# One more TensorE product behind each of the first six levels of a chunked recurrence

**Trace summary.** One profiled execution on the slowest core, in us unless ns is written; L12 is line 12 of the kernel. 1 busy time (PEld: TensorE's weight loads), 2 busy tenths in 40 slices (PEclk: granted clock), 3 DMA queues, 4 the chain that ended last, 5 costly groups with the idle time before them and its releaser, 6 DMA issues. The chain is left out here.

```text
span 2373.3 us, 47274 instructions
## 1 busy us (share of the span) xinstructions
PE 2167.6 (91%) x17792; PEld 1695.0 (71%) x17792; DVE 1413.6 (60%) x2572; ACT 1092.8 (46%) x1700; POOL 872.3 (37%) x957
## 2 busy tenths in 40 slices
PE   7999899899867799999999899999999999999990
PEld 7666667679856799996555477777777777777760
DVE  4667455422186545544672467777777777777765
ACT  3355433322143333331220266676666666676652
POOL 0112311000142000000343257767776767677763
PEclk9999899899978899999999999999999999999995
DMA  4000333311000555441042489999999999999944
GB/s 154 14 1 1 135 118 134 103 54 45 31 25 2 192 176 177 148 131 60 28 153 96 156 280 319 303 309 323 304 298 318 313 308 327 302 310 314 290 148 169
DMA packets 104577, 419.42 MB, mean 177 GB/s; under 512 B 26278, under 2 KB 37606, under 8 KB 74502
## 3 DMA queue, kind: packets, MB, share of 16 engines
q1 hardware_dynamic: 64038, 320.69, 37.9%
q0 software_dynamic: 40144, 96.21, 15.7%
q10 hardware_dynamic: 288, 1.05, 0.1%
HBM read 374.69 MB, written 63.09 MB: 184 GB/s over the span
## 5 line engine op out<-in xcount | busy, mean ns | idle before, releaser
L2676 DVE TENSOR_TENSOR split<-mix,split 128x2048 fp32r<-128x2048 f32 x140 | 320.1, 2287 | 241.2 <-ACT split L2601 203.1
L2452 POOL DMA_INDIRECT y_rows<-mix x140 | 363.5, 2596 | 117.2 <-issue 86.9
L2529 PE MATMUL banks<-split 128*128 128x512 f32 x1680 | 402.7, 395 | 0.3 <-DVE split L2676 0.3
L2529 PEld LDWEIGHTS banks<-split 128*128 128x128 f32 x1680 | 310.4, 188 | 77.0 <-issue 14.4
L2601 ACT CAST split<-mix 128x2048 fp32r<-128x2048 f32 x140 | 266.9, 1908 | 0.0
L1990 POOL DMA_INDIRECT slot_table<-route x72 | 69.5, 966 | 465.8 <-DVE route L2228 446.2
L2550 PE MATMUL banks<-split 128*128 128x512 f32 x840 | 211.4, 401 | 4.7 <-DVE split L2705 4.7
L1777 PE MATMUL banks<-merge_split 128*128 128x368 f32 x1152 | 201.6, 332 | 4.5 <-DVE merge_split L1842 4.5
L1777 PEld LDWEIGHTS banks<-merge_split 128*128 128x128 f32 x1152 | 195.5, 190 | 5.1 <-DVE merge_split L1842 5.0
L2435 POOL DMA_INDIRECT hq<-x_rows,mix x136 | 149.7, 1100 | 82.9 <-POOL mix L2427 60.1
L2550 PEld LDWEIGHTS banks<-split 128*128 128x128 f32 x840 | 153.8, 190 | 34.9 <-issue 4.8
(11 more groups left out here) (401 smaller groups left out, 4023.5 us busy)
## 6 DMA issues: line engine op xcount, KB each, us to landing
mix<-in_w_exp_down SPq DMA_DIRECT2D x70, 1024.0 KB
mla<-in_w_exp_gate SPq DMA_DIRECT2D x35, 1024.0 KB
mla<-in_w_exp_up SPq DMA_DIRECT2D x35, 1024.0 KB
mix<-in_w_exp_gate SPq DMA_DIRECT2D x35, 1024.0 KB
mix<-in_w_exp_up SPq DMA_DIRECT2D x35, 1024.0 KB
raw<-in_w_merge SPq DMA_DIRECT2D x32, 768.0 KB
merge_rest<-in_w_merge SPq DMA_DIRECT2D x15, 768.0 KB
raw<-in_w_cols SPq DMA_DIRECT2D x11, 512.0 KB, 4.6
```

The lines of the kernel that those rows point to most:

```text
L2452: pool.indirect_dma_start(out=dst, in_=src[:, s], in_offset=None, compute_op=ALU.add, out_offset=bass.IndirectOffsetOnAxis(ap=si[:, s, 2 * ...
L2529: ins = pe.matmul(PS[:, MBANK].rearrange("p (j n) -> p j n", j=2), xr[:, a, k], wr[:, s, GATE:UP + 1, b, DEXP * k:DEXP * (k + 1)], start=( ...
L2676: dve.tensor_tensor(parts(s, j)[:, LO], raw[s][j], parts(s, j)[:, HI].bitcast(F32), ALU.subtract).then_inc(parted[j], 1)
```

**Starting point.**

| what | value |
|---|---|
| median of 3 runs | 2381.16 us |
| the runs | 2383.53, 2374.51, 2381.16 us |
| the profiled execution | 2375.11 us |
| its span, first to last instruction | 2373.3 us |
| mean granted clock of TensorE | 0.957 of full |
| full pairs of the recurrence in the span | 646.3 to 741.1 us |

**Computes.**

```python
def hgrn_chunk(S0, q, k, v, log_f):
    # S_t = diag(f_t) S_{t-1} + k_t v_t^T,  o_t = S_t^T q_t, over one chunk
    cum = jnp.cumsum(log_f, axis=2)
    ...
    attn = jnp.einsum('bhtd,bhsd,bhtsd->bhts', q, k, decay)
    o = (jnp.einsum('bhts,bhsv->bhtv', attn, v)
         + jnp.einsum('bhtd,bhdv->bhtv', q * jnp.exp(cum).astype(dt), S0))
    ...
    return o, S.astype(S0.dtype)
```

**Patch.** Behind the sixteen products of `near`, and behind the signal that they give, PE makes one more product at each of the levels 0 to 5: the identity by itself, 128 by 128, into columns 384 to 511 of bank 7. No engine reads these columns before they are written again, and the product waits for nothing and signals nothing. It stands 6 times for each of the 8 full chunks, 48 times in all. The last chunk of 80 calls `near` without `level` and gets none.

```diff
             if l < 6:
                 near(c)
+                pe.matmul(PS[:, 7, 384:512], S.ident, S.ident, start=True, stop=True, skip_group_check=True)
             elif l == 6:
```

**After the run.** New time over old: 1.0038, so close to no change.

| | before | changed |
|---|---|---|
| median of 20 runs | 2379.05 us | 2383.98 us |
| lowest and highest | 2369.02, 2385.46 | 2377.14, 2396.57 |
| ratio, 95% interval | | 1.0038 (1.0024 to 1.0052) |
| the profiled span | 2373.3 us | 2380.9 us |

The change costs time: 4.9 us by the medians, about 9 us (0.0038 x 2379) by the ratio, with 5.7 to 12.4 as its interval. That is the side on which the forecast lay, and by both under half a percent. In its working several terms were wrong, and in part they cancelled.

A forecast was written before the change was run, and what follows sets the result against it. Bound: the recurrence's chain passing between PE and DVE at every level, with ACT at pair starts and ends. Terms +0.5 - 0.9 + 7.3 - 2.2 - 0.5 = +4.2 us, put on the 2378.6 mean: 2383 us, range 2373 to 2392.

The forecast's parts named there:

- the case forecast: Whole kernel: the terms as summed, +4.2 us, 2383 us; given a chance of 0.62.
- a queue: Rival: each product delays chunk 1 or the next level everywhere; 18.7 us (2397) at 0.39 us each; chance 0.08.
- The rival with the held clock: Clock stays high through all four pairs, both cold starts go: -0.6 to -2.7 us, 2376 to 2378 us; chance 0.22.
- the sum: Over the four pairs: +0.5 - 0.9 + 7.3 - 2.2 - 0.5 = +4.2 us.
- The price of one product: Each new product on PE between small ones: 0.39 us warm (lower bound 0.22), 0.6 us cold.
- The rule of the Trainium skill: Weight loads overlap running matmuls only in another row group; so 0.30 + 0.39 us a product; weighed against the trace.
- The first pair: 12 cold products, half of chunk 0's 0.24 us lateness counted six times: +0.5 us; earlier clock rise saves 0.9 us.
- Pairs two to four: Four products at levels 0 and 1 on the path, plus 0.3 at level 3: 1.9 us warm, 2.7 cold; 7.3 altogether.
- the half microsecond of the warm level 0: Second pair's level 0: 64 loads take 0.65 us instead of 1.14 once the clock has risen; part of the 0.9.
- The cold start: Start of pairs three and four: costs 2.2 us (9.06 against 6.84); half expected back in each, -2.2 us together.
- The half microsecond at its end: Fourth pair's end: DVE waits 1.43 us for level 7, of which 0.5 us was to be saved.
- such a delay: Sign of the queue: chunk 1's products late by 0.3 us or more at levels 2, 4 and 5.

The follow-up runs named there:

- both traces of the changed kernel: The changed kernel's profiled execution, span 2380.9 us, and a second execution of it unchanged, ratio 1.0027 against the kernel before.
- the other three traces with these products: Changed kernel executed again (1.0027), first pair's 12 products alone (0.9992), changed kernel with seven more products in each last-chunk wait (1.0034), all against the kernel before.

**Why the prediction was right, and where it was not.**

*Time and direction.* Forecast +4.2 us, measured +4.9 by the medians and about 9 by the ratio; the case forecast, neither the clock held through nor a queue, is the one that happened in pairs two to four. The rival with the held clock came true in a part: the third pair starts warm in both traces of the changed kernel. That 2383 lies within 1 us of the median is partly luck. By place the sum was about +0.1, +1.4, +1.6 and +1.1 us for the four pairs and nothing behind them. The first trace has +2.4, +1.5, -0.7, +3.2 and +4.8, which is 11.3 us, and the second +2.2, +1.5, -0.7, +0.5 and +2.6, which is 6.0. One pair's term was right; the others were off to both sides.

*The price of one product.* Between small products it was mis-sized: 0.39 taken and 0.45 measured warm, 0.6 taken and 0.79 measured cold. The sum took the 0.22 and 0.39 us from one full load's start to the next, but ahead of small products the loads' whole length counts, 0.30 and 0.50 us; cold, the way back takes 0.22 us too, for 0.13. The other slip goes the other way: "every new product has small ones on either side" doesn't hold for chunk 1 at levels 0 and 1, where full products follow 0.22 us behind. The two cancel, and at full clock the four products on the path cost 0.37 us each. The rule of the Trainium skill (TensorE: Matmul & The Clock Gate, "The mechanism") would have given 0.69 warm; the trace lies between, nearer to the overlap seen in the outputs.

*The first pair* is the step that failed: "With the gaps filled, I expect the rise well before 666.17", for a cost of +0.5 and a gain of 0.9. PE worked from 649.28 on with stops of a quarter of a microsecond, but for one longer by 1.1 us in level 3, for which the profile names no releaser, and yet the clock stayed at 1.2 GHz until 663.18. That is 18.7 us behind the pair's first product, where it was 19.9 before; in the other three traces with these products it was 18.4, 23.7 and 28.6. The cost was too small because only chunk 0's product was held against chunk 1, and half of that counted. Chunk 1's product delays chunk 0 of the next level just so: from level 1 to level 5 a group starts every 1.31 us, and PE became the slow engine of the whole pair. That is the queue of the rival, in this pair alone. The pair takes 20.6 to 21.8 us, against 18.4 to 19.7 without products. The bf16 products, shorter, gave 19.69.

*Pairs two to four.* That four products of a pair are on the path and the others mostly hide is shown at full clock: 1.5 and 0.6 us, 2.1 in all where 1.9 was the sum. The second pair pays 1.5 us where 1.4 was the sum (1.9 less the half microsecond of the warm level 0). The cold start was mis-sized, 2.2 us for 2.8 to 3.0: the 6.84 us that it was measured against began at 1.2 GHz themselves, with 64 loads in 1.14 us. The third pair was to pay 2.7 and get 1.1 back, and it gained 0.7, as all of its start turned warm. The fourth was to pay 1.1 net and paid 3.2 or 0.5, with 10.5 or 3.5 us of it at 1.2 GHz. The half microsecond at its end didn't come: from level 5 to the last chunk it takes 6.90 us before, at a mean clock of 0.76, and 6.90 in the changed kernel at full clock. One sign was badly chosen, too. Behind chunk 0's products at level 2 chunk 1's come 0.81 us later, where the loads of both took 0.65 in all; such a delay was to show the queue, and yet most of it hides.

*The end of the stage* was left out. Of it the prediction had no more than "in the fourth DVE waits 1.43 us for it at 740.18, of which I take 0.5 us". The last stretch gave 4.83 us in one trace and 2.56 in the other. Before, the clock was low at the end of the fourth pair, 737.84 to 741.26, and back for the last chunk; in the changed kernel the low stretches come later, onto outputs and turnings that DVE waits for (eight matmuls in 1.65 us at 757.52, against 1.06 at full clock). Over all fourteen traces the length of the last stretch goes with the time at 1.2 GHz in it: 45.4 us with 7.8 (two traces), 46.4 to 46.6 with 11.7 to 12.5 (three), 47.0 to 48.0 with 15.3 to 15.6 (five), 48.7 with 18.0, 50.2 with 23.5, 51.4 with 25.0 and 53.9 with 30.0. Executions of one and the same program differ in this way (50.2 and 47.9 us, 46.6 and 45.4), so there it is the clock and not the instructions. Why the falls come where they do stays open, and no run of the changed kernel took them away.

**What to carry to other kernels.**

A product put in to keep TensorE awake is free only where TensorE itself waits for another engine; price it at the lower clock, and between the shapes that stand around it. Look at where the clock will be low after the change, not only at whether the total of low time shrinks: the same 3.4 us at 1.2 GHz cost nothing at the end of the third pair, where ACT is last, and 1.6 us on the outputs, where PE is. Here the products belong behind levels 6 and 7, where two timings gave 0.9977 and 0.9989, and 0.9979 with levels 2 to 5 added; the intervals end at 0.9997, 1.0011 and 1.0000, so the gain is small and not certain. All three also have the products in the last chunk's waits, which weren't tried apart.

**What was not expected of the hardware.**

In the first pair PE was busy with small and full products for 11.80 of the 12.62 us from 649.28 to 661.90, at 1.2 GHz, and the clock rose only at 663.18, while at the end of the second pair it rose behind 3.42 us in which PE was busy for 2.98. The Trainium skill (TensorE: Matmul & The Clock Gate, "What's actually happening") has the clock set by how busy the engine has been; the busy time that the profile shows doesn't rank these two stretches so, and no run here tells what does.
